# One set of score banks and four filler banks in three of six attention stages

**Trace summary.** How to read it: one execution, slowest core, us unless ns; L and a number is a source line. 1 busy time by engine, 2 the same in 40 slices (tenths; PEclk the granted TensorE clock), 3 DMA queues, 4 the chain that set the end, 5 groups by cost and what they waited for, 6 DMA issues and landing times.

```text
span 1239.7 us, 20993 instructions; the slowest of 8 cores (1207.6 to 1239.7 us)
## 1 busy us (share of the span) xinstructions
PE 908.7 (73%) x7932; PEld 442.2 (36%) x7932; DVE 525.5 (42%) x943; ACT 619.2 (50%) x792; POOL 356.9 (29%) x411
## 2 busy tenths in 40 slices
PE   1555578876879867898889685858767758887875
PEld 0244234433344333343434343423433324333332
DVE  0056345232544455553446343333225363654353
ACT  0163145543654444454767866644754534546551
POOL 2035240121304312432322343232321322422414
PEclk9987679787978988998899897877988868989997
DMA  8970853536500000030000291000400000100011
GB/s 197 266 190 2 135 170 132 167 90 82 70 16 3 18 10 1 35 120 10 1 2 1 44 224 32 2 1 10 94 1 1 1 17 18 72 15 1 7 80 69
DMA packets 41301, 74.56 MB, mean 60 GB/s; under 512 B 8880, under 2 KB 17328, under 8 KB 41200
## 3 DMA queue, kind: packets, MB, share of 16 engines
q1 hardware_dynamic: 27600, 53.12, 14.1%
q0 software_dynamic: 13600, 20.09, 10.1%
HBM read 79.90 MB, written 9.45 MB: 72 GB/s over the span
## 4 chain that ended last, share of the span: by engine, by line
PE 47%; DVE 17%; issue 12%; ACT 9%; DMA 7%; POOL 5%; SPq 1%; DVEq 1%; ACTq 0%; POOLq 0%
PE pp L727 10%; PE pp L764 7%; PE pp L872 7%; PE pp L841 7%; PE pp L679 4%; DMA wo<-w_ada 4%; ACT pt L1063 4%; PE pp L700 3%; PE pp L595 2%; PE pp L615 2%; PE pp L638 2%; ACT junk L933 1%; POOL xb L1584 1%; SPq L1715 1%; DVE R L1209 1%
## 5 line engine op out<-in xcount | busy, mean ns | idle before, releaser
L1063 ACT ACTIVATE pt<-pp 128x1024 bf16<-128x1024 f32 x448 | 437.7, 1023 | 317.6 <-PE pp L841 294.6
L727 PE MATMUL pp<-xn,wi 128*128 128x512 bf16 x672 | 171.7, 398 | 24.3 <-DVE R L1261 6.8
L1584 POOL TENSOR_TENSOR xb<-R,xb 128x512 f32<-128x512 f32 x64 | 83.4, 1305 | 137.1 <-DVE R L1328 135.2
L872 PEld LDWEIGHTS pp<-kv,pt 128*128 128x128 bf16 x2304 | 86.2, 102 | 71.5 <-issue 70.0
L841 PE MATMUL pp<-qg,kv 64*128 64x512 bf16 x576 | 99.3, 421 | 15.2 <-ACT pt L1063 13.9
L872 PE MATMUL pp<-kv,pt 128*128 128x65 bf16 x2304 | 104.2, 201 | 4.3 <-DVE R L1407 3.8
L1506 POOL TENSOR_SCALAR ss<-ss 128x8 f32<-128x8 f32 x42 | 13.0, 310 | 291.3 <-DVE ss L1154 291.3
L727 PEld LDWEIGHTS pp<-xn,wi 128*128 128x128 bf16 x672 | 61.2, 101 | 100.1 <-issue 9.9
L1328 DVE TENSOR_TENSOR R<-pp,gbc 128x512 f32<-128x512 f32 x64 | 43.9, 688 | 110.3 <-PE pp L764 98.2
L764 PE MATMUL pp<-wo,qg 128*128 128x512 bf16 x256 | 76.1, 412 | 16.9 <-DVE qg L1319 8.4
L679 PE MATMUL pp<-wi,xn 128*128 128x512 bf16 x224 | 66.2, 437 | 17.4 <-DVE qg L1226 7.2
(11 more groups left out here) (165 smaller groups left out, 1279.7 us busy)
## 6 DMA issues: line engine op xcount, KB each, us to landing
wo<-w_ada SPq DMA_DIRECT2D x96, 256.0 KB, 5.6
xb<-xs SPq DMA_DIRECT2D x5, 2048.0 KB, 14.8
wi<-w_in POOLq DMA_DIRECT2D x2, 3072.0 KB, 31.9
wi<-w_in POOLq DMA_DIRECT2D x4, 1024.0 KB, 14.7
ys<-xb SPq DMA_DIRECT2D x8, 512.0 KB, 2.6
mixf<-rows POOLq DMA_DIRECT2D x14, 256.0 KB, 7.5
gbc<-gsc SPq DMA_DIRECT2D x6, 512.0 KB, 4.5
xb<-xp SPq DMA_DIRECT2D x1, 2048.0 KB, 13.5
```

The lines of the kernel that those rows point to most:

```text
L727: mm = first(e.matmul(banks[b], lhsT=wi[:, k, FEATS[name]:FEATS[name] + 128], rhs=xn_of(t)[:, k, :], start=(k == 0), stop=(k == 7)))
L872: mm = e.matmul(banks[4 + ab][:, 66 * i:66 * i + 65], lhsT=pt[:, idx % NPT, ab * 512 + i * 128:ab * 512 + (i + 1) * 128], rhs=V[:, vt, ab, ...
L1063: e.activation(out=pt[:, idx % NPT, :], in_=pp[:, st * 512:(st + 2) * 512], func=AF.Exp, scale=0.125)._wait_ge(*at("st", a, idx)).then_inc ...
L1584: e.tensor_tensor(out=x, in0=R3[:, m % 2, :], in1=x, op=ALU.add)._wait_ge(*at("dve_om", t, i, nn)).then_inc(*up("pool_acc", t, i, nn))
```

**Starting point.**

- median of 3 runs: 1238.57 us (1226.91 to 1246.33)
- the profiled execution: 1241.28 us, span 1239.7 us
- TensorE matmul busy: 908.7 us (73%)
- VectorE busy: 525.5 us (42%)
- ScalarE busy: 619.2 us (50%), of which exponentials 437.7 us (448 of 1023 ns)
- GpSimd busy: 356.9 us (29%)
- first attention, 181 to 367 us: TensorE busy 146.35 us of 186, granted clock 0.85
- third, fourth and fifth, 568 to 997 us: TensorE busy 323.54 us of 429

**Task.**

```python
def _attend(q, k, v):
    ...
    def one(qblk):
        s = jnp.einsum('bqkgd,btkd->bkgqt', qblk, k).astype(jnp.float32) * scale
        p = jax.nn.softmax(s, axis=-1)
        return jnp.einsum('bkgqt,btkd->bqkgd', p.astype(v.dtype), v)
    ...

def _layer(...):
    xn = _rmsnorm(x, norm_g) * (1 + scl) + shift
    proj = xn @ w_in
    q, k, v, z_a, h_c, b_c, c_c, z_c, u_p, z_p = jnp.split(proj, SPLIT_IDX, axis=-1)
    ...
    attn = _attend(q, k_all, v_all) * jax.nn.silu(z_a)
    conv = b_c * _short_conv(c_c * h_c, conv_w, conv_b) * jax.nn.silu(z_c)
    pool = _pool_mix(u_p, pool_w, pool_scale) * jax.nn.silu(z_p)
    out = jnp.concatenate([attn, conv, pool], axis=-1) @ w_out
    return x + gate * out, k, v
```

**Patch.**

`PAIRED` names the third, fourth and fifth attention. They stay as they were. In the first, second and sixth an item uses banks 0 and 1 only, so its scores wait for the exponential of the item before; values follow one item later; ScalarE does its filler work after every exponential; and the ring of the fillers is banks 6, 7, 2, 3.

```diff
+PAIRED = (S0[2], S0[3], S1[0])
...
                 feed = stream(plan)
+                paired = a in PAIRED
+                ahead = 2 if paired else 1
...
-                    st = 2 * (idx % 2)
+                    st = 2 * (idx % 2) if paired else 0
...
-                    if idx < 2:
+                    if idx < ahead:
                         wait(*freed[st])
...
-                            if idx >= 2 and ab == 0:
-                                mm._wait_ge(*at("act_exp", a, idx - 2))
+                            if idx >= ahead and ab == 0:
+                                mm._wait_ge(*at("act_exp", a, idx - ahead))
...
-                            if (ab, i) == (0, 0) and idx >= n - 2:
+                            if (ab, i) == (0, 0) and idx >= n - ahead:
                                 mm._wait_ge(*at("act_exp", a, idx))
...
-                for p in range(0, n, 2):
-                    scores(p)
-                    scores(p + 1)
+                for p in range(0, n, ahead):
+                    for idx in range(p, p + ahead):
+                        scores(idx)
                     if p:
-                        values(p - 2)
-                        values(p - 1)
-                    for idx in (p, p + 1):
+                        for idx in range(p - ahead, p):
+                            values(idx)
+                    for idx in range(p, p + ahead):
                         for _ in range(counts[idx]):
                             next(feed)
-                    if p + 1 in turned:
-                        for _ in attended(*turned[p + 1]):
-                            pass
-                values(n - 2)
-                values(n - 1)
+                        if idx in turned:
+                            for _ in attended(*turned[idx]):
+                                pass
+                for idx in range(n - ahead, n):
+                    values(idx)
...
-                    ring_banks[0] = (6, 7)
+                    ring_banks[0] = (6, 7) if a in PAIRED else (6, 7, 2, 3)
...
-                    if idx % 2 and idx > 1:
+                    if a in PAIRED and idx % 2 and idx > 1:
                         wait(("pv", a, idx - 3))
-                    st = 2 * (idx % 2)
+                    st = 2 * (idx % 2) if a in PAIRED else 0
                     e.activation(out=pt[:, idx % NPT, :], in_=pp[:, st * 512:(st + 2) * 512], func=AF.Exp,
                                  scale=0.125)._wait_ge(*at("st", a, idx)).then_inc(*up("act_exp", a, idx))
-                    if idx % 2:
+                    if a not in PAIRED:
+                        for u in ends[idx]:
+                            unit(u)
+                    elif idx % 2:
                         for u in ends[idx - 1] + ends[idx]:
                             unit(u)
```

More of the change, by code:

```diff
@@ L850, in scores @@
                                               rhs=q[64 * ab:64 * ab + 64, j, sq * 256:(sq + 1) * 256], start=True, stop=True)
-                                if idx >= 2 and (sq, ab) == (0, 0):
-                                    mm._wait_ge(*at("act_exp", a, idx - 2))
+                                if idx >= ahead and (sq, ab) == (0, 0):
+                                    mm._wait_ge(*at("act_exp", a, idx - ahead))
                     mm.then_inc(*up("st", a, idx))
```

**After the run.** The kernel now needs 4.2% less time.

| | before | after |
|---|---|---|
| median, slowest core | 1234.88 us (4 runs) | 1179.05 us (4 runs) |
| ratio after to before | | 0.9576, 95% interval 0.9505 to 0.9648 |
| profiled execution: us, span | 1241.28, 1239.7 | 1180.31, 1178.7 |
| TensorE matmul busy | 908.7 us (73%) | 901.1 us (76%) |
| ScalarE busy | 619.2 us (50%) | 628.9 us (53%) |

The kernel became 4.2% faster by the ratio; the medians lie 56 us apart. (The ratio is not the quotient of the two medians, which is 0.9548.) I had forecast no change.

A forecast was written before the change was run, and what follows sets the result against it. The prediction took TensorE to set the pace in the first, second and sixth attention. Minus 36 us (banks), plus 27 (switching) and plus 6 (one score set) summed to minus 3 us, giving 1235 us, 80% range 1212 to 1260.

The forecast's parts named there:

- the size of the gain from the banks: First, second and sixth attention: four filler banks instead of two remove waits for a bank, minus 36 us.
- 60% of some 60 us of bank waits: Bank waits of some 40 us in the first two stages and 20 in the sixth; 60% expected to go.
- the order, an item at a time: First, second and sixth attention: score-and-value rounds double from 116 to 232, adding switching on TensorE, plus 27 us.
- The price of switching between scores, values and fillers: On TensorE, entering a block costs about 0.11 us, each score-and-value round about 0.23 us.
- One score set: In the three changed stages TensorE rarely waits for an exponential before it can write scores, plus 6 us.
- The way to a slower kernel: ScalarE's waits for VectorE reach TensorE: 46 us, less a gain of 20, ending at 1265; slower by over 2%: 0.12.
- a share that no row gave: The 60% of the 60 us of bank waits expected to go with four filler banks in the three stages.

**Why the prediction was wrong.**

The forecast was 1235 us, with 1212 to 1260; the time is 1179.05. Part of its mechanism was right: TensorE sets the pace in the first, second and sixth attention, and part of its idle time is a wait for one of two filler banks. The main cause of the gain is that ring of banks. With the ring cut to two again and all else changed, the kernel took 1245.1 us; with three 1184.9 us; with four 1179.1 us.

**The failed step is the size of the gain from the banks: 36 us forecast, 66 us measured** (1245.1 to 1179.1). The part of it that I had in the sum was nearly right: 60% of some 60 us of bank waits, 36 us, and TensorE's idle time in the three stages fell by 40 us from two banks to four. These waits are short, up to some 4 us each, and the first added bank is worth 60 of the 66 us. What failed is that the sum had no term for TensorE's clock, without a reason. Behind a gap of 2.4 us TensorE ran at half speed, and four matmuls took 1.75 instead of 1.03 us. With the waits gone, the same matmuls of the three stages are busy 25 us less (496.1 to 471.2 us). Of that, some 19 us can be put down to the clock, by an estimate: the loss, (1 - granted clock) times duration, falls by 21.5 us, and in the third attention of the kernel before, with the same instructions and the same idle time, a core that lost 6.5 us more took 5.8 us longer. Where the last 7 us or so of the 66 come from is open. The granted clock stood at 0.85 to 0.92 in the stages of the kernel before, and I read it as a given.

**The second failed step is the order, an item at a time: plus 27 us forecast, about nothing measured** (with it, two score sets and two filler banks 1235.3 us, against 1233.6 before). The price of switching between scores, values and fillers was close. TensorE's busy time rose by 22.8 us over the three stages, at a loss to the clock that was even 1.7 us smaller: 0.20 us for each of 116 more rounds, where I had 0.23. Timelines agree: a pair's scores and values take 0.54 + 0.50 us, those of one item 0.32 + 0.26 us, and about 0.1 us more passes between the last filler and the scores each time, which makes 0.22 us for one more round. The Trainium skill, "TensorEngine Tiling (Array Packing)", section "Key Properties", says that a change of the tiling mode drains TensorE. The scores here use 64 rows of the array each and everything else 128, and the trace agrees with a cost at these borders, but no run varied the mode alone.

What the forecast left out on that side is idle time: TensorE's fell by 13 us with the order alone. That ScalarE empties banks sooner in this order is the likely reason and not shown. Even so the three stages were 8.8 us longer in the profiled execution; some 8 us less passed ahead of them, between them and behind them, in parts that the order doesn't touch. With one profile of each kernel that second difference stays unexplained.

**One score set, plus 6 us forecast,** cost 10 us (1245.1 against 1235.3) with two filler banks; with four it was not measured. The wait that the term stood for, of score matmuls for an exponential, came out larger: about 16 us in the three stages, half of it in the first. In part it replaces one: with two sets value matmuls wait about 10 us for exponentials. The way to a slower kernel, 0.2 us of waiting in each of 232 items or 46 us, did not open. Its sum, 1265 us, had also left out the 27 us of switching; with them it would have been 1292 us.

So against the forecast the banks came out 30 us better, the order some 25 us better and the one set 4 us worse; the last 5 us are that the sum started from 1238.6 us, where the kernel before took 1233.6 us beside these kernels. The range of plus and minus 2% was too narrow for a sum of two large opposite terms, of which one rested on a share that no row gave. That two of three terms missed in the same direction is why the time lies so far outside it.

**What to carry to other kernels.**

Where one engine sets the pace, count the buffers that it must find empty against the time that its helpers take to empty them, and price the step from two to three first: here the third bank was worth 60 us and the fourth 6. When you price waits of TensorE, add what the granted clock gives back, from a pair of stretches with the same work and a different clock. Then weigh the uses of a bank against each other: here a second set of score banks was worth 10 us, measured with two filler banks, and the first bank given to the fillers 60 us, in stages with 2.4 to 2.7 us from one exponential of 1.02 us to the next.

**What the runs showed of the hardware.**

- A single gap of 2.4 us in TensorE's work was followed by a stretch at half clock, in which four matmuls took 1.75 us where 1.03 us is usual. Cores that execute the same instructions with the same idle time differ by the clock: the third attention of before took 127.7 us on core 3 and 133.5 us on core 1, at clocks of 0.94 and 0.89.
- Halving the blocks of 64-row score matmuls and 65-column value matmuls costs TensorE about 0.20 us per extra round of scores and values, and that shows as busy time and not as idle time.
- With the same matmuls and the same idle time, 1 us more of (1 - granted clock) times duration came with 0.89 us of time.
